# Modulation sums of the MLP's shift and scale on GpSimd during the projections instead of on VectorE in the long-convolution stage

**Profiler page.** One profiled execution on the slowest core, in us unless ns is written; L12 is line 12 of the kernel. 1 busy time (PEld: TensorE's weight loads), 2 busy tenths in 40 slices (PEclk: granted clock), 3 DMA queues, 4 the chain that ended last, 5 costly groups with the idle time before them and its releaser, 6 DMA issues. The chain is left out here.

```text
span 1907.8 us, 44979 instructions
## 1 busy us (share of the span) xinstructions
PE 1794.9 (94%) x19187; PEld 1327.8 (70%) x19187; DVE 996.6 (52%) x1844; ACT 652.1 (34%) x1233; POOL 350.4 (18%) x508
## 2 busy tenths in 40 slices
PE   6999989999989979999989999989998999999998
PEld 5777667777766763343357776767777787888887
DVE  7666445555467641121177865756667674323334
ACT  5455443534323222221145632021212343213421
POOL 1000054524344421101000000013222011001100
PEclk9999999999999979989999999999998999999999
DMA  6222111101149579999971213510001423332331
GB/s 228 81 92 75 58 62 42 37 31 42 53 133 366 189 290 380 409 408 407 409 267 56 67 34 126 182 56 15 25 11 62 166 90 121 99 99 89 99 99 45
DMA packets 76430, 267.18 MB, mean 140 GB/s; under 512 B 11408, under 2 KB 13840, under 8 KB 74832
## 3 DMA queue, kind: packets, MB, share of 16 engines
q1 hardware_dynamic: 65040, 236.02, 34.2%
q10 hardware_dynamic: 5616, 15.99, 2.4%
q0 software_dynamic: 5584, 12.40, 1.8%
HBM read 250.27 MB, written 21.50 MB: 142 GB/s over the span
## 5 line engine op out<-in xcount | busy, mean ns | idle before, releaser
L218 DVE TENSOR_TENSOR weights_lo<-ring,weights_hi 128x1024 fp32r<-128x1024 f32 (+1 forms) x134 | 165.7, 1239 | 146.5 <-ACT weights_hi L214 146.5
L214 ACT CAST weights_hi<-ring 128x1024 fp32r<-128x1024 f32 (+1 forms) x134 | 137.0, 1025 | 240.3 <-PE ps L244 228.4
L243 PE MATMUL ps<-wide_b_round,weights_hi 128*128 128x512 f32 (+1 forms) x368 | 135.4, 368 | 0.0
L242 PE MATMUL ps<-mlp_hi,weights_hi 128*128 128x512 f32 (+1 forms) x327 | 121.3, 371 | 1.2 <-DVE weights_lo L218 1.1
L244 PE MATMUL ps<-mlp_hi,weights_lo 128*128 128x512 f32 (+1 forms) x327 | 120.5, 368 | 0.0
L243 PE MATMUL ps<-mlp_lo,weights_hi 128*128 128x512 f32 (+1 forms) x327 | 120.4, 368 | 0.0
L242 PE MATMUL ps<-wide_a_round,weights_hi 128*128 128x512 f32 x216 | 91.7, 424 | 0.6 <-DVE wide_b_round L735 0.6
L242 PE MATMUL ps<-h_tail,weights_hi 128*128 128x512 f32 x232 | 91.4, 394 | 0.7 <-DVE weights_lo L218 0.6
L244 PE MATMUL ps<-h_tail,weights_lo 128*128 128x512 f32 x232 | 91.1, 393 | 0.0
L243 PE MATMUL ps<-h_tail_rest_round,weights_hi 128*128 128x512 f32 x232 | 90.4, 390 | 0.0
L4589 POOL TENSOR_TENSOR h_scaled<-h_scaled 128x512 f32<-128x512 f32 x32 | 33.8, 1056 | 297.9 <-ACT h_scaled L4563 297.9
(11 more groups left out here) (694 smaller groups left out, 4195.1 us busy)
## 6 DMA issues: line engine op xcount, KB each, us to landing
ring<-stream_in SPq DMA_DIRECT2D x207, 512.0 KB, 3.4
moe_ring<-stream_in SPq DMA_DIRECT2D x112, 512.0 KB
wide_b<-stream_in SPq DMA_DIRECT2D x32, 512.0 KB
w_mod<-w_mod_in ACTq DMA_DIRECT2D x24, 512.0 KB, 6.6
xT<-w_mod_in SPq DMA_DIRECT2D x16, 512.0 KB, 4.3
gates_parked<-gates_late SPq DMA_DIRECT2D x14, 256.0 KB, 2.6
na_rel<-rel_in POOLq DMA_DIRECT2D x4, 640.0 KB, 4.2
xT<-xT_in SPq DMA_DIRECT2D x4, 512.0 KB, 5.8
```

Source lines behind the costliest of these rows:

```text
L214: act.copy(self.hi[:, i % self.n, at:], w[:, at:]).then_inc(self.cast.sem, self.cast.up())
L218: ins = eng.tensor_tensor(self.lo[:, i % self.n, at:], self.unit(i)[0][:, at:], self.hi[:, i % self.n, at:], ALU.subtract)
L242: pe.matmul(out, left[0], right[0], start=start, stop=False, **kw)
L243: pe.matmul(out, left[0], right[1], start=False, stop=False, **kw)
```

**Starting point.**

- time, median of 3: 1904.61 us (1900.66 to 1905.05)
- profiled execution, span: 1907.8 us
- TensorE busy: 1794.9 us (94%)
- VectorE busy: 996.6 us (52%)
- ScalarE busy: 652.1 us (34%)
- GpSimd busy: 350.4 us (18%)
- 1040 to 1160 us (projections), TensorE / VectorE busy: 119.5 / 88.3 us of 120
- 1200 to 1255 us (long convolution), TensorE / VectorE busy: 54.0 / 38.7 us of 55

**Computes.**

```python
silu_c = jax.nn.silu(c)
sh1, sc1, g1, sh2, sc2, g2 = jnp.split((silu_c @ w_mod[l] + b_mod[l])[:, None, :], N_MOD, axis=-1)
...
h = modulate(x, norm1_g[l], sh1, sc1)
y, yc = mixer(h, hc, rows, with_ctx_out, w_in[l], w_out[l], ...)     # Hyena | GLA | GatedDeltaNet
x = x + g1 * y
x = x + g2 * sq_relu_mlp(modulate(x, norm2_g[l], sh2, sc2), w_mlp1[l], w_mlp2[l])

def modulate(x, g, shift, scale):
    return rmsnorm_2(x, g) * (1 + scale) + shift

def hyena_mix(z, n_seg, seg_len, conv_w, conv_b, filt, d_skip):
    """Order-2 Hyena: y = x2 * (h2 (*) (x1 * (h1 (*) v))), long convs via FFT with zero padding to 2L."""
    ...
    for o, gate in enumerate((x1, x2)):
        conv = jnp.fft.irfft(jnp.fft.rfft(y, n=2 * l, axis=1) * filt_f[None, :, o], n=2 * l, axis=1)[:, :l]
        y = gate * (conv + d_skip[o].astype(F32) * y)
    return y.astype(z.dtype)
```

**Modification.** The tiles of `w_mod` are loaded in halves of 128x512 during the projections, into three buffers of that stage, on the same queue as the ring's weights: five loads after each unit from the sixteenth on. GpSimd multiplies each half by its column (an operation of its own) and adds it to one of two sums. In the long-convolution stage VectorE's steps and the loads are gone, both `mod_sums` stand after the first order's spectra, and the last `keep_busy` has 20 calls instead of 5.

```diff
--- before.py
+++ after.py
@@ -3010,6 +3010,9 @@
 CONV = {"k": 7, "v": 7, "q": 7, "hy": 3}
 
 
+MOD_STEPS = 4 * DB
+
+
 def dft_by_freq(k):
 
     return k.dram["dft"].rearrange("p (i f) n -> f p i n", i=2)
@@ -3027,6 +3030,9 @@
         gq_in, gk_in = d_gate[:, 0, :], aT
         row = k.sb("gate_rows", [P, 512 + 16], st)
         root, picks = d_gate[:, 2, :], d_gate[:, 1, 0:64]
+        free_g = g_gate.rearrange("p b t -> p (b t)")
+        mod_total = [k.A[:, 0:2, :].rearrange("p b t -> p (b t)"), free_g[:, 0:UNIT]]
+        mod_slot = [free_g[:, UNIT:UNIT + T], a2[:, :, :].rearrange("p d n -> p (d n)"), row[:, 0:T]]
         pre = d_gate[:, 1, 64:64 + 24 * NT2].rearrange("p (i c n) -> p i c n", i=3, n=8)
         scaled_x = room[:, 0:DB * T].rearrange("p (b t) -> p b t", t=T)
         with k.block() as block:
@@ -3038,6 +3044,7 @@
             silu_done, squared, summed, rooted, inverted, blank_r = (
                 k.sig("l2_" + x) for x in ("silu_done", "squared", "summed", "rooted", "inverted", "filled"))
             e_done, x_done, gate_chain = k.sig("e_done"), k.sig("gate_min_done"), k.sig("gate_chain")
+            mod_in, mod_stepped = [k.sig(f"mod_landed{i}") for i in range(3)], k.sig("mod_steps")
 
             def has_dve(i):
                 return units[i][0] in WITH_CTX or units[i][0] in CONV
@@ -3407,8 +3414,31 @@
                 pool.memset(gq[:, :, :], 0.0).then_inc(pads.sem, pads.up())
                 pool.memset(gk[:, :, :], 0.0).then_inc(pads.sem, pads.up())
 
+                def mod_step(m):
+                    n, half = divmod(m, 2)
+                    c, x = k.silu_c[:, n % DB, 0:1], mod_slot[m % 3]
+                    total = mod_total[n // DB][:, half * T:(half + 1) * T]
+                    pool.wait_ge(mod_in[m % 3].sem, mod_in[m % 3].at(16 * (m // 3 + 1)))
+                    if n % DB == 0:
+                        pool.tensor_scalar(total, x, c, None, ALU.mult).then_inc(mod_stepped.sem, mod_stepped.up(2))
+                        return
+                    pool.tensor_scalar(x, x, c, None, ALU.mult).then_inc(mod_stepped.sem, mod_stepped.up())
+                    pool.wait_ge(mod_stepped.sem, mod_stepped.at(2 * m + 1))
+                    pool.tensor_tensor(total, total, x, ALU.add).then_inc(mod_stepped.sem, mod_stepped.up())
+
+                for m in range(MOD_STEPS):
+                    mod_step(m)
+
             @block.sync
             def _(sp):
+                def load_mod(m):
+                    n, half = divmod(m, 2)
+                    if m == 0:
+                        sp.wait_ge(gate_chain.sem, gate_chain.at(6))
+                    if m >= 3:
+                        sp.wait_ge(mod_stepped.sem, mod_stepped.at(2 * (m - 2)))
+                    sp.dma_start(mod_slot[m % 3], k.dram["w_mod"][3 * DB + n][:, half * T:(half + 1) * T]).then_inc(mod_in[m % 3].sem, mod_in[m % 3].up(16))
+
                 a, n = MAT["gla_a2"]
                 sp.dma_start(a2[:, :, :], k.dram["mats"][:, a:a + n].rearrange("p (d n) -> p d n", d=2)).then_inc(got.sem, got.up(16))
                 a, n = ROW["gla_b"]
@@ -3416,7 +3446,10 @@
                 a, n = ROW["a_log"][0], 16
                 sp.dma_start(row[:, 512:528], k.dram["rows"][:, a:a + n].broadcast_to([P, n])).then_inc(got.sem, got.up(16))
                 sp.dma_start(k.dram["x_mid"], k.xT[:, :, :]).then_inc(saved.sem, saved.up(16))
-                k.stream(sp, N, 0)
+                for i in range(N + 1):
+                    k.stream(sp, i, 0)
+                    for m in range(max(0, 5 * (i - 16)), min(MOD_STEPS, 5 * (i - 15))):
+                        load_mod(m)
                 sp.wait_ge(saved.sem, saved.at(16))
                 sp.wait_ge(w.done.sem, w.done.at(place["gk", 0] + 1))
                 sp.dma_start(k.B[:, :, :], k.dram["filter"]).then_inc(filter_in.sem, filter_in.up(16))
@@ -3436,7 +3469,7 @@
         k.stage_end()
 
 
-def stage_hyena(k, u, yT, room):
+def stage_hyena(k, u, yT, total):
 
     NF = 4
     with ExitStack() as st:
@@ -3445,8 +3478,7 @@
         tmp = k.sb("hy_tmp", [P, 4, HY_C], st)
         vt, Y = k.sb("hy_vt", [P, NT, HY_C], st), k.sb("hy_Y", [P, 2 * NF, HY_C], st)
         H = k.B
-        wide = room.rearrange("p (i n) -> p i n", n=UNIT)
-        wm, total = [wide[:, i, :] for i in range(3)], wide[:, 3, :]
+        totals = [k.A[:, 0:2, :].rearrange("p b t -> p (b t)"), total]
         orders = [(u[:, 2:4, :], u[:, 0:2, :]), (u[:, 4:6, :], yT)]
         src = u[:, 0:2, :]
         with k.block() as block:
@@ -3454,23 +3486,21 @@
             chain = k.sig("chain_v")
             v_ready, v_done, V_ready = k.sig("v_ready"), k.sig("v_copied"), k.sig("V_ready")
             tmp_done, Y_done, c_ready, y_done = k.sig("tmp_done"), k.sig("Y_done"), k.sig("c_ready"), k.sig("y_done")
-            mod_in, mod_done, m_ready, m_added = [k.sig(f"mod_landed{i}") for i in range(3)], k.sig("mod_summed"), k.sig("mod_ready"), k.sig("mod_added")
+            m_ready, m_added = k.sig("mod_ready"), k.sig("mod_added")
 
             @block.sync
             def _(sp):
                 for f in range(2):
                     sp.dma_start(late[:, f, :].rearrange("p (i n) -> p i n", i=2), dft_by_freq(k)[2 + f]).then_inc(dft_in[f].sem, dft_in[f].up(16))
                 sp.dma_start(inv[:, :, :], k.dram["inv"]).then_inc(inv_in.sem, inv_in.up(16))
-                for n in range(2 * DB):
-                    if n >= 3:
-                        sp.wait_ge(mod_done.sem, mod_done.at(n - 2))
-                    sp.dma_start(wm[n % 3], k.dram["w_mod"][3 * DB + n]).then_inc(mod_in[n % 3].sem, mod_in[n % 3].up(16))
 
             @block.tensor
             def _(pe):
                 def turn(o, b):
                     if o:
                         pe.wait_ge(y_done.sem, y_done.at(b + 1))
+                        if b == 0:
+                            pe.wait_ge(m_added.sem, m_added.at(2))
                     for t in range(NT):
                         mm = pe.transpose(k.ps[:, b if o else 1 + b, t * P:(t + 1) * P], src[:, b, t * P:(t + 1) * P], k.c("ident"))
                     mm.then_inc(v_ready.sem, v_ready.up())
@@ -3487,8 +3517,6 @@
                 def back(o, b):
                     if o:
                         pe.wait_ge(y_done.sem, y_done.at(b + 1))
-                        if b == 0:
-                            pe.wait_ge(m_added.sem, m_added.at(1))
                     for f in range(NF):
                         if b == 0:
                             pe.wait_ge(Y_done.sem, Y_done.at(NF * o + f + 1))
@@ -3503,22 +3531,20 @@
                 pe.wait_ge(v_done.sem, v_done.at(2))
                 for f in range(NF):
                     spectrum(0, f)
+                mod_sums(k, pe, totals[0], 0, 0)
+                mod_sums(k, pe, totals[1], 0, DB).then_inc(m_ready.sem, m_ready.up())
                 pe.wait_ge(inv_in.sem, inv_in.at(16))
                 back(0, 0)
                 back(0, 1)
                 turn(1, 0)
                 keep_busy(k, pe, 10, 7)
-                pe.wait_ge(mod_done.sem, mod_done.at(DB))
-                mod_sums(k, pe, total, 2).then_inc(m_ready.sem, m_ready.up())
                 turn(1, 1)
                 pe.wait_ge(v_done.sem, v_done.at(4))
                 for f in range(NF):
                     spectrum(1, f)
                 back(1, 0)
                 back(1, 1)
-                pe.wait_ge(mod_done.sem, mod_done.at(2 * DB))
-                mod_sums(k, pe, total, 0).then_inc(m_ready.sem, m_ready.up())
-                keep_busy(k, pe, 5, 7)
+                keep_busy(k, pe, 20, 7)
 
             @block.scalar
             def _(act):
@@ -3554,23 +3580,12 @@
                     dve.wait_ge(chain.sem, chain.last)
                     dve.tensor_tensor(dst[:, b, :], dst[:, b, :], gate[:, b, :], ALU.mult).then_inc(y_done.sem, y_done.up())
 
-                def mod_steps(first, end):
-                    for n in range(first, end):
-                        c = k.silu_c[:, n % DB, 0:1]
-                        dve.wait_ge(mod_in[n % 3].sem, mod_in[n % 3].at(16 * (n // 3 + 1)))
-                        if n % DB == 0:
-                            if n:
-                                dve.wait_ge(m_ready.sem, m_ready.at(1))
-                            dve.tensor_scalar(total, wm[n % 3], c, None, ALU.mult).then_inc(mod_done.sem, mod_done.up())
-                        else:
-                            dve.wait_ge(mod_done.sem, mod_done.at(n))
-                            dve.scalar_tensor_tensor(total, wm[n % 3], c, total, ALU.mult, ALU.add).then_inc(mod_done.sem, mod_done.up())
-
-                def mod_add(i):
-                    a = 3 * DB + i * DB
-                    dve.wait_ge(m_ready.sem, m_ready.at(i + 1))
-                    dve.tensor_tensor(k.mod[:, a:a + DB, 0], k.ps[:, 0 if i else 2, 0:DB], k.cols[:, COL["b_mod"][0] + a:COL["b_mod"][0] + a + DB],
-                                      ALU.add).then_inc(m_added.sem, m_added.up())
```

(20 more changed lines are left out.)

**Effect.** Run time went up by 0.66%.

The changed kernel takes 1919.34 us (median of 7, 1917.35 to 1924.38) against 1904.64 us before on the same chip (median of 7, 1900.66 to 1910.14). The ratio is 1.0066, 95% interval 1.005 to 1.0083, so 12.6 us slower (9.5 to 15.8). The text goes by this ratio; the two medians as they stand are 14.7 us apart. The forecast was 1908 us, with a range up to 1914.

What follows compares the result with a forecast made beforehand. TensorE was taken to set the pace: the sum blocks stay at 2 x 1.10 us and the filler adds 15 x 0.24 = +3.6 us, with no gain elsewhere. The forecast was 1908 us, between 1903 and 1914.

Steps and rivals of the forecast that it cites:

- the longer filler: End of the long convolution: filler calls go from 5 to 20, 15 x 0.24 = +3.6 us on TensorE, standing at the barrier.
- 13 us in hand for the last weights: Projections: weight unit 21 issued at 1150 us after 27 GpSimd steps from 1082 us, against its cast at 1163.3 us.
- a step at 2.1 to 2.5 us: GpSimd in the projections: addition 1.06 us and product 0.94 us, with the handovers 2.1 to 2.5 us.
- slack: Projections: VectorE was said to have some slack for contention with GpSimd; no size was given.
- a row of 0.94 us: Profile row of the kernel before, used to estimate the product in one GpSimd step at 0.94 us.
- a row of 1.06 us: Profile row of the kernel before, used to estimate the addition in one GpSimd step at 1.06 us.
- the gate chain: Projections: GpSimd's new steps were to start when the second gate chain has ended, 1080.4 + 1.8 = 1082 us.
- The rival: Projections: GpSimd steps over 3.2 us, last weights late, TensorE waiting 8 us more, 1916 us; slower by over 0.3%: 0.28.
- the two blocks of sums: Long convolution: two blocks of 32 tiny sum matmuls, 1.10 us each, kept and moved ahead of the first inverse transform, unchanged.
- taking 19.5 us of work from VectorE there gives nothing: Long convolution: the 16 VectorE steps lay in VectorE's slack, so removing them frees no time by itself.

**Why the prediction was wrong.**

The change moved the modulation sums to GpSimd and put their loads into the queue that also carries the projections' weights. The kernel went from 1904.6 to 1919.3 us, ratio 1.0066 (1.005 to 1.0083), 12.6 us; 1908 us had been forecast, all of it from the longer filler.

**Main cause.** The transfers of SyncE's queue leave in the order of the program, and each load of a half tile waits until GpSimd has freed a buffer. The last unit of weights was issued behind the thirtieth load, at 1166.4 us, where all weights had left by 1118 us before. ScalarE's cast of it came at 1170.1 us, 7.7 us later than before when both traces are counted from the same operation, since the first one starts 0.9 us earlier in the changed kernel (1170.1 - 1163.3 + 0.9). Behind that cast in ScalarE's order stands the work that a reciprocal on VectorE waits for, and TensorE needs the reciprocal: it stood for 8.1 us, against 0.4 before. It resumed at half clock, granted 0.50 for 4 us, which cost 2.2 us more. 7.7 + 2.2 = 9.9 us is what the projections grew, from 196.2 to 206.1 us. With GpSimd's 32 steps kept in full and only the loads after the third left out, the projections took 198.1 us and the kernel was at a ratio of 1.0014 (0.9998 to 1.003).

**The step that failed: 13 us in hand for the last weights, from the length of a GpSimd step.** The last weights leave after 27 steps of GpSimd; the prediction put a step at 2.1 to 2.5 us, so all of them at up to 67.5 us, and found them ready 13 us early. They took 82.0 us, 3.0 us each on average. Two things made them long.

- *Contention, 8.7 us.* Nine VectorE operations of 128x1024 with two SBUF inputs fell into these steps, and beside each of them one GpSimd operation was lengthened, in the plainest case from 1.29 to 2.52 us. The prediction looked for contention on VectorE's side, where it saw slack, and priced none on GpSimd's.
- *Operands, 5.8 us.* The product was sized by a row of 0.94 us, a minimum and maximum against two constants; with a column of SBUF as its factor the same shape takes 1.57 us. The trace of before had that form too, at 1.57 us (the row stands below). The addition was sized by a row of 1.06 us, a product whose two inputs are the same tile; with two different tiles it takes 1.29 us, and other rows of before showed 1.27 us. An undisturbed step of product and addition is thus 2.9 us. The prediction also counted 27 such steps, where four are a product alone, so that the undisturbed 27 come to 82.0 - 8.7 = 73.3 us.

Two terms were put at nothing: the first half tile takes 2.7 us to land after the gate chain, and the weights need 3.8 us from issue to cast, while the prediction held the time of issue against the time of the cast. By these numbers steps without contention, an estimate, would have had the cast at 1084.0 + 73.3 + 0.4 + 3.8 = 1161.5 us, 0.9 us before it was due at 1162.4 us (0.4 us is the last load's own issue). So the operands and the two missing terms used up the margin, and the contention made the weights late. No run takes VectorE's operations away; this split is read from the rows.

**The mechanism was named, as a rival.** The prediction gave late weights as its strongest way to a slower kernel: steps over 3.2 us beside VectorE, TensorE waiting 8 us more, 1916 us. That is close to what came: product and addition together averaged 3.2 us over these steps, TensorE waited 8.1 us, and the kernel took 1919.3 us. That the wait fits so well is in part luck, because the two missing terms, 6.5 us, and the four short steps nearly cancel. The forecast itself went by 2.5 us as the longest step, though the rows of before showed 1.57 us for such a product and 1.27 us for such an addition:

```profile
L1614 POOL TENSOR_TENSOR rw_bk<-kkT,rw_aT 128x512 f32<-128x512 f32 x8 | 10.2, 1271 | 0.6
...
L2090 POOL TENSOR_SCALAR hy_net<-hy_net,cols 128x512 f32<-128x512 f32 x1 | 1.6, 1572 | 9.8 <-ACT hy_net L1887 9.8
```

The rival left out the half clock after the wait.

**What the prediction did not look at: everything else in that queue.** It followed one transfer, the last unit of weights. Behind the loads also stood the filter, twelve moves between buffers and the DFT tiles, and the stage ends only when these have landed. With four loads instead of five ahead of each unit the weights were on time and TensorE's wait of 8.1 us was gone, yet the stage still took 204.4 us and the ratio was 1.0071 (1.0046 to 1.0096): the queue was free only at 1173.4 us, the filter and the moves left together, the moves took up to 8.3 us to land instead of 2.0 to 2.7, and TensorE waited 11.7 us at the barrier instead of 3.6. The loss had only moved.

**Rivals.** Contention that slows VectorE and through it TensorE: no, since with GpSimd's work whole and the queue free the projections lost 1.9 us, and those are GpSimd's own end, 1.9 us after VectorE's old one. Contention in the other direction, VectorE lengthening GpSimd's operations, is part of the cause, as said above; it cost nothing but GpSimd's own 1.9 us once the queue was free. The bytes or number of the loads: no, since with all 32 loads in place and the additions left out, a step of 1.7 us, the projections took 197.0 us and the ratio was 1.0011 (0.9995 to 1.0027).

**The long convolution: right in sum.** Forecast were +3.6 us, all from the filler, with the two blocks of sums at no cost; the stage grew by 3.2 us, from 65.9 to 69.1 us. The two blocks of sums, moved ahead of the first inverse transform, put it off by 2.2 us; the middle of the stage gave 1.2 us back, one block being gone from there; and at its end 4.63 us of filler stand where a block and a short filler had taken 2.4 us. With five filler calls again the stage took 66.5 us and the ratio was 1.0049 (1.003 to 1.0068); with five calls and four loads a unit it took 65.8 us, and the ratio was 1.004 (1.002 to 1.006). The granted clock after the stage was 1.00 with either filler. It was right too that taking 19.5 us of work from VectorE there gives nothing: with the short filler the stage was as long as before, 65.8 against 65.9 us.

**Left open.** The loads were not tried on a queue of their own. By the run with three loads GpSimd alone would then still end the stage 1.9 us late, so with the short filler, too, that kernel would be expected at or a little above the time of the kernel before; this is an estimate. How much earlier the weights would leave with VectorE's two-input operations out of the way was not tried. What follows the two stages scatters from 650.5 to 658.3 us between the profiled executions of all these kernels, with its instructions unchanged; no cause of that was sought.

**What to carry to other kernels.**

A load that waits for a consumer holds everything behind it in its queue, so before placing such loads list all that the queue carries up to the next barrier, and give each its deadline; moving one transfer forward handed the wait to the next here. An idle engine is free only if its work fits at the length that it has beside its neighbours: from GpSimd's first step to the last work of VectorE in that stage there were 99.3 us in the kernel before, and the 32 steps took 99.2 us in one kernel and 101.3 us in another. Size an operation by a row with the same kinds of operands, not merely the same shape, and when the sum ends in a margin, compute the length of a step at which it is used up.

**What the runs showed of the hardware.**

A GpSimd multiplication of 128x512 by a column took 1.57 us, more than the addition of two tiles at 1.29 us. On VectorE the product of a tile twice as large, 128x1024, with the same column took 0.75 us in the kernel before, and a product of two tiles of 128x512 took 0.69 us:

```profile
L3555 DVE TENSOR_TENSOR wide_a<-wide_a 128x512 f32<-128x512 f32 x4 | 2.8, 691 | 0.1
...
L3564 DVE TENSOR_SCALAR xT<-xT,silu_c 128x1024 f32<-128x1024 f32 x2 | 1.5, 748 | 0.0
```

The Trainium skill says in "GPSIMD Engine Reference", section "Engine selection", that on GpSimd elementwise work with two inputs is about twice slower than on VectorE and work with one input is roughly at line rate. The trace agrees on two inputs, 1.29 against 0.69 us. It doesn't on one input with a column as factor, 1.57 us for half of what VectorE did in 0.75 us; here the measurement decides.

Contention between GpSimd and VectorE was mostly one-sided. Beside VectorE operations with two SBUF inputs GpSimd's additions of 1.29 us grew to 2.5 us and in one place to 4.06 us, and its products of 1.57 us to as much as 3.13 us. VectorE's differences beside them kept their median of 1.22 us; two of ten took 1.62 and 1.64 us, those that began 0.7 us into a GpSimd addition.

Twelve moves of 32 to 144 KB issued right behind a load of 2 MB landed after 5.5 to 8.3 us; in the kernel before, where they left 7.4 us behind that load, they took 2.0 to 2.7 us.
